# A retention state's bf16 copy and its masked keys as a unit of their own, ahead of the sample that uses them

### What does this kernel compute?

```python
def odd_mixer(h, pos, s_ret, w_in, ret_norm_w, w_out):
    q, k, v, g = split_cols(h @ w_in, ODD_SPLITS)
    ...
    o, s_new = chunked_decay_attention(q, k, to_heads(v, H_C), ld, s_ret)
# chunked_decay_attention, per sample and head, with 8 tokens:
#   o     = intra-chunk part + (q * exp(b)) @ s
#   s_new = exp(b_last) * s + k_scaled^T @ v
```

### What was edited?

The copy on ScalarE and the masking on VectorE leave the first unit of a sample and become a unit `on`. For sample j + 1 it stands between the two halves of sample j; for sample 0 it stands with the load of the parked tensors (`sload`). The first two state loads of a pass are issued by SyncE in `sload` too; the later ones stay where they were. No instruction is added or taken away, and the buffers keep their numbers.

```diff
-        units = [[("sload", g, p)]] + [[("os", g, p, j, v)] for j in range(16) for v in range(2)]
+
+        units = [[("sload", g, p), ("on", g, p, 0)]]
+        for j in range(16):
+            units += [[("os", g, p, j, 0)] + ([("on", g, p, j + 1)] if j < 15 else []), [("os", g, p, j, 1)]]
...
-            elif k == "os" and u[4] == 0:
-                _, g, p, j, v = u
+            elif k == "on":
+                _, g, p, j = u
                 s = j % NS0
-                E.wait_ge(d_s0[s], u)
+                E.wait_ge(d_s0[s], ("os", g, p, j, 0))
                 before = ("os", g, p, j - 2, 0) if j >= 2 else None
                 if before:
                     E.wait_ge(s0m, before)
...
+            elif k == "on":
+                _, g, p, j = u
+                E.wait_ge(d_ss, p)
+                if j >= 2:
+                    E.wait_ge(s0k, ("os", g, p, j - 2, 1))
+                ts(out=KX[j % 2][:, :], in0=SSK[:, :], scalar1=BM[:, j:j + 1], scalar2=None, op0=ALU.mult).then_inc(*s0v.tick(u))
             elif k == "os":
                 _, g, p, j, v = u
                 s = j % NS0
                 if v == 0:
-                    E.wait_ge(d_ss, p)
-                    if j >= 2:
-                        E.wait_ge(s0k, ("os", g, p, j - 2, 1))
-                    ts(out=KX[j % 2][:, :], in0=SSK[:, :], scalar1=BM[:, j:j + 1], scalar2=None, op0=ALU.mult).then_inc(*s0v.tick(u))
...
                     dma(out=dst, in_=src).then_inc(*d_ss.tick(p))
+                for j in range(2):
+                    load_state(("os", g, p, j, 0))
...
-                    if j == 0:
+                    if j == 0 and not rest:
                         load_state(u)
-                        load_state(u[:3] + (1,) + rest)
+                        load_state(u[:3] + (1,))
```

More of the change, by code:

```diff
@@ L827, in tensor_program @@
                 _, g, p, j, v = u
-                E.wait_ge(s0c, ("os", g, p, j, 0))
+                E.wait_ge(s0c, ("on", g, p, j))
                 if v == 0:
@@ L835, in tensor_program @@
                     ins.then_inc(*s0m.tick(u))
-                E.wait_ge(s0v, ("os", g, p, j, 0))
+                E.wait_ge(s0v, ("on", g, p, j))
                 pk = take(4 + v * (p % 2), s0u, u)
```

### Where does the old version spend its time?

How to read it: one execution, slowest core, us unless ns; L and a number is a source line. 1 busy time by engine, 2 the same in 40 slices (tenths; PEclk the granted TensorE clock), 3 DMA queues, 4 the chain that set the end, 5 groups by cost and what they waited for, 6 DMA issues and landing times.

```text
span 3949.6 us, 60509 instructions; the slowest of 8 cores (3933.8 to 3949.6 us)
## 1 busy us (share of the span) xinstructions
PE 3318.8 (84%) x21014; PEld 1991.8 (50%) x21014; DVE 1452.3 (37%) x3094; ACT 1470.9 (37%) x2718; POOL 540.7 (14%) x799
## 2 busy tenths in 40 slices
PE   7985489998889997679999777898967899877898
PEld 4642246564456654345655334565644576544554
DVE  2255432325432314553232454413165413344332
ACT  2254332324442314552323434423255423344422
POOL 1122210001210010221000111100112110011200
PEclk9997699999999998889999888999987999988899
DMA  9655476543457765657643445768758866455570
GB/s 166 96 85 93 107 118 99 89 70 73 87 100 129 175 103 109 146 107 126 113 73 79 109 113 105 117 97 168 105 128 164 144 114 114 92 126 140 95 124 33
DMA packets 209379, 437.66 MB, mean 111 GB/s; under 512 B 26285, under 2 KB 78013, under 8 KB 209088
## 3 DMA queue, kind: packets, MB, share of 16 engines
q0 software_dynamic: 107728, 308.79, 49.0%
q1 hardware_dynamic: 101360, 125.01, 10.0%
HBM read 683.64 MB, written 58.85 MB: 188 GB/s over the span
## 4 chain that ended last, share of the span: by engine, by line
PE 64%; DVE 12%; ACT 9%; issue 7%; DMA 5%; POOL 1%; SPq 1%; DVEq 0%; ACTq 0%; POOLq 0%
PE PS L673 16%; PE PS L664 14%; PE PS L660 14%; PE PS L701 7%; PE PS L689 4%; PE PS L719 3%; DVE TMP L1139 2%; DVE X L1099 2%; DMA WSR<-wgu 2%; PE PS L651 2%; DVE YB L1096 1%; DVE XN L1134 1%; ACT HB L1089 1%; PE PS L838 1%; DMA hgrn_s<-WDR 1%
## 5 line engine op out<-in xcount | busy, mean ns | idle before, releaser
L660 PE MATMUL PS<-XN,WSR 128*128 128x384 bf16 (+1 forms) x4224 | 765.9, 322 | 59.3 <-DMA WSR<-wgu 26.0
L1096 DVE TENSOR_TENSOR HB<-SGR,PS 128x384 bf16<-128x384 f32 (+1 forms) x528 | 280.7, 532 | 1335.3 <-PE PS L664 1168.7
L664 PE MATMUL PS<-XN,WSR 128*128 128x384 bf16 (+1 forms) x4224 | 749.9, 321 | 5.5 <-DVE HB L1096 5.5
L673 PE MATMUL PS<-HB,WDR 128*128 128x384 bf16 (+1 forms) x4224 | 667.5, 317 | 0.0
L660 PEld LDWEIGHTS PS<-XN,WSR 128*128 128x128 bf16 x4224 | 415.5, 99 | 331.2 <-issue 106.2
L904 ACT ACTIVATE SGR<-PS 128x384 f32<-128x384 f32 (+1 forms) x528 | 248.4, 471 | 805.7 <-PE PS L660 781.9
L664 PEld LDWEIGHTS PS<-XN,WSR 128*128 128x128 bf16 x4224 | 417.4, 99 | 251.7 <-issue 23.8
L673 PEld LDWEIGHTS PS<-HB,WDR 128*128 128x128 bf16 x4224 | 413.1, 98 | 233.0
L701 PE MATMUL PS<-XN,WSR 128*128 128x384 bf16 (+2 forms) x2544 | 506.0, 355 | 14.8 <-ACT HB L924 5.5
L701 PEld LDWEIGHTS PS<-XN,WSR 128*128 128x128 bf16 (+1 forms) x2544 | 266.6, 108 | 191.4 <-issue 82.3
L1383 POOL DMA_DIRECT2D WSR<-wgu x264 | 140.9, 535 | 1447.4 <-PE PS L664 1234.5
(11 more groups left out here) (175 smaller groups left out, 3065.1 us busy)
## 6 DMA issues: line engine op xcount, KB each, us to landing
WSR<-wgu POOLq DMA_DIRECT2D x264, 512.0 KB, 6.1
WDR<-wd POOLq DMA_DIRECT2D x96, 704.0 KB, 14.7
WSR<-ewin POOLq DMA_DIRECT2D x84, 512.0 KB, 7.5
WSR<-owin POOLq DMA_DIRECT2D x72, 512.0 KB, 6.4
WDR<-sret SPq DMA_DIRECT2D x64, 512.0 KB, 5.5
ret_s<-WDR SPq DMA_DIRECT2D x64, 512.0 KB, 6.0
WSR<-owout POOLq DMA_DIRECT2D x24, 512.0 KB, 7.7
yT<-YB SPq DMA_DIRECT2D x5, 1536.0 KB, 8.0
```

The source lines that it names most:

```text
L660: ins = mm(pg[:, 0:n], w[:, 0, kc, :], XN[b][:, kc, 0:n], start=kc == 0, stop=kc == 7)
L664: ins = mm(pu[:, 0:n], w[:, 1, kc, :], XN[b][:, kc, 0:n], start=kc == 0, stop=kc == 7)
L673: ins = mm(py[:, 0:n], WD[m][:, j, :], HB[b][:, j, 0:n], start=j == 0, stop=j == 21)
L1096: return tt(out=out, in0=a, in1=b2, op=ALU.mult)
```

### How long did it take before?

| what | value |
|---|---|
| profiled execution, time / span of its slowest core | 3951.14 us / 3949.6 us |
| PE busy | 3318.8 us, 84% |
| DVE busy / ACT busy | 1452.3 us, 37% / 1470.9 us, 37% |
| mean granted TensorE clock, that core | 0.918 |
| L1089, ScalarE's state copy, x64 | 1048 ns median of one |
| state load (L1509), state store (L1631), x64 each, 512 KB | 5.5 us and 6.0 us median, issue to landing |
| the four passes (us from the span's start) | 1525 to 1725, 2150 to 2425, 2860 to 3065, 3440 to 3680 |

### What did the forecast say?

TensorE was taken as bound in the four passes by the copy's place in ScalarE's order. Idle time 120 us plus clock 30 us, less 5 us, gave likeliest 3812 us, 8 times in 10 between 3745 and 3890 us.

### Did it help?

Change in run time: -2.4%.

The changed kernel takes 3860.39 us (median of 4 runs, 3854.19 to 3863.06) against 3956.55 us (4 runs) of the kernel before: a ratio of 0.9757 with a 95% interval of 0.974 to 0.9774, 96 us less. The predicted 3812 us had the direction right and expected 145 us less; 3860.39 us lies inside the stated range of 3745 to 3890 us. Lines of the changed file are one to seven higher: TensorE's products are L837 and L841, ScalarE's copy is L1092, VectorE's mask L1355, its additions L1102 and L1366, the state's load L1514 and store L1638.

What follows compares the result with a forecast made beforehand.

Steps and rivals of the forecast that it cites:

- the one that was named: Four passes: TensorE waits 184.2 us in 57 of 64 samples for ScalarE's copy, queued behind evictions; most waits should end.
- the sum: Whole kernel: 120 us idle time plus 30 us clock, less 5 us for ScalarE and VectorE held at pass starts.
- the idle time kept: TensorE's waits for the copy in the four passes: 65% of 184 us counted as gained, 120 us.
- Waits of 1 to 3 us in the even passes: ScalarE's copy meets its state load in shrunken even passes: some waits of 1 to 3 us, evictions held behind.
- The clock's term: TensorE's lower clock after the 57 waits, about 1.7 us each, up to 95 us: a third counted, 30 us.
- The rival that would have made the kernel slower: ScalarE waits for nearly every load, holding evictions: 256 us lost against 225 us gained, near 3988 us; slower 0.04.

### Why the prediction held in direction and was off in its terms

The kernel went from 3956.55 to 3860.39 us, 96 us less where 145 us had been forecast. The measured cause of the gain is the one that was named: TensorE stood still for ScalarE's copy of a sample's state because the copy came, in ScalarE's order, behind evictions of the same stretch. With the copy one unit ahead this wait of the slowest core fell from 184.2 us in 57 of 64 samples to 36.0 us in 7. Moving the copy alone, with VectorE's masking of the keys left in place, gave a ratio of 0.9816 to the kernel before, 73 us and so three quarters of the gain (the change has 0.9757); moving the masking alone gave 0.9992, nothing.

The masking was not in the sum at all. TensorE's wait for it was 6.8 us before, what showed beneath the longer wait for the copy. With the copy alone moved it became 72.2 us on the slowest core, and moving the masking too was worth some 23 us. A hidden wait is worth nothing while the longer one stands, and something once that is gone.

The term that was mis-sized is the idle time kept: 65% of 184 us, 120 us, was counted as gained. On core 4 the wait for the copy fell by 144 us (179.8 to 36.0), but TensorE's idle time by 42.0 us only, 29% (42 to 68 us over the eight cores). What took the rest is other waits of TensorE: over the span of core 4, those apart from the ones in front of the state's product rose from 418 to 512 us (611.1 - 193.3 and 567.8 - 56.1). Of these 94 us some 51 lie in the even passes, the first and the third, and some 39 in the odd ones, the second and the fourth. Two things stand behind them:

- ScalarE now meets the loads. Waits of 1 to 3 us in the even passes had been expected: a store and a load in a row were put at some 14 us, and the copy at 13 to 14 us behind the store. The trace shows 99.2 us in 17 waits, 5.8 us each and 14.70 us at worst. In that worst one the store took 10.8 us until the next load could be issued and that load 10.5 us more, and ScalarE came to the copy only 6.7 us after the store's issue (1623.66 - 14.70 - 1602.29): the samples do not follow each other evenly, and the two before it had started 5.8 us apart (1602.38 and 1608.21), where the pass has some 12 us for each on the mean. The evictions in ScalarE's queue stood behind the copy. With a fourth state buffer, which lets a load go without waiting for the latest store, the even passes were 10 and 17 us shorter than with three (both kernels with nine weight buffers for ten); with the copies left out, 9 and 18 us.
- Other steps had been hidden. In the odd passes hardly more is to be had from the copy: without any copies they are only 3 us shorter each. Yet their waits for other things rose by those 39 us, mostly waits on the prompt's attention and norms, which the wait for the copy had probably covered. Part of it is SyncE's order: with the stores of the states left out the odd passes were 11 and 12 us shorter, and TensorE's wait behind the prompt's carried state, whose loads SyncE issues behind such a store, fell by 10 and 12 us, though these loads took no less time. For the rest no run separates what was hidden from what a held ScalarE makes.

The Trainium skill, in "DMA: Bandwidth & Descriptors", section "Anatomy of one DMA — SWDGE (gpsimd) path", says, of transfers that GpSimd issues, that a transfer signals its end only when the last byte is confirmed at its target, and that DMA engines wait for no semaphore, so that the wait stands on the queue that issues. The trace, where SyncE issues, agrees with the second: the next load shows on SyncE's queue only 10.8 us after the store that empties its buffer. What part of these 10.8 us is the confirmation, no run here shows.

The clock's term, 30 us, was somewhat too small: TensorE did the same matmuls in 3258.5 instead of 3302.8 us on core 4, 44.3 us less, of which 34.6 us lie in the passes (35 to 54 us over the eight cores). The granted clock of the first three passes rose (0.79 to 0.86 in the first), that of the fourth did not (0.87 and 0.86). Behind a wait of 3.05 us before the change, sixteen matmuls had taken 4.44 us where sixteen others took 2.76 us, so that wait cost also the slow work after it. The Trainium skill states this in "TensorE: Matmul & The Clock Gate", section "Part 1: The HAM clock gate": the engine works at the lower of two clocks after idleness and at the higher after sustained work. The trace agrees in three of the four passes of core 4, with the higher granted clock where there are fewer waits.

So where 120 us of idle time and 30 us of clock stood in the sum, core 4 gave 42.0 us of idle time and 44.3 us of busy time. That the measured time still lies between 3745 and 3890 us is owed to the width of that range, and for a small part to errors of opposite sign, and not to these terms.

The rival that would have made the kernel slower, ScalarE held by nearly every load with some 4 us in each of 64 samples, was right in kind and wrong in extent. It happened in 17 samples, and mostly in the even passes, 41.6 and 42.2 us there against 9.0 and 6.4 us in the odd ones. That fits the pace: 16 samples take about 195 us in an even pass and about 270 us in the first odd one.

### What carries over to other kernels?

When an operand is prepared on a busy in-order engine, its place in the common order decides when it is ready; moving it ahead of the work that the consumer is doing meanwhile costs little on an engine with slack (the odd passes). Before counting a removed wait as gained, look for the second operand behind the same wait, and for what the moved instruction will itself wait for: here a three-buffer ring of load, update and store that had been long enough only because the copy was late. Here the slow instances of a transfer, not its median, set what the in-order queue lost (10.8 and 10.5 us where 14 us in all had been counted).

### What did the runs show of the hardware that was not expected?

A 512 KB load and a 512 KB store, with medians of 5.2 and 4.6 us from issue to landing in the changed kernel, took 10.5 and up to 10.8 us in one chain of the first pass, where the DMA engines are busy 0.73 of the time. On core 4 with four state buffers, at shares of 0.81 and 0.88 in the two even passes, the median load there took 8.3 us, against 6.4 and 5.7 us with three (shares of 0.74 and 0.77), so part of what an earlier issue gives is paid back in transfer time.

Nearly half of the gain was not idle time: on core 4, 34.6 us of the passes' gain came from the same matmuls running faster, and 46.5 us from less idleness. And one weight buffer less, nine for ten, raised TensorE's wait for the channel mixer's weights from 26.4 to 125.6 us and the time by 3.2% (1.0074 over 0.9757, ratios to the kernel before), more than the whole change had brought.
